# Seven rotating PSUM banks in the input stage, with all four tiles modulated ahead of the query norms and two weight groups split on GpSimd

## The diff under test

The rotation of the input stage goes over seven banks instead of six, in both layers. ScalarE and VectorE now do the stats and the modulation of tiles 2 and 3 ahead of any `squares` and `gqa_rows`; ScalarE casts the high parts of D behind the modulation of tile 3 and ahead of `squares(0)`. In layer 0 the low parts of F and D go from VectorE to GpSimd; VectorE waits for them before the low parts of A.

```diff
--- before.py
+++ after.py
@@ -153,8 +153,8 @@
     order = []
     turn = [0]
 
-    def rotate(key):
-        order.append((key, turn[0] % 6))
+    def rotate(key, of=6):
+        order.append((key, turn[0] % of))
         turn[0] += 1
 
     def mods(place):
@@ -169,14 +169,14 @@
         for t, what in LAYER_START:
             if what == "tr1":
                 for half in range(2):
-                    rotate(("tr1", l, t, half))
+                    rotate(("tr1", l, t, half), 7)
             else:
                 if t == 0 and l == 0:
                     order.append((("modT", 0), 7))
-                rotate(("F", l, t))
+                rotate(("F", l, t), 7)
         for n, key in enumerate(in_products(l)):
             if key[0] != "F":
-                rotate(key)
+                rotate(key, 7)
             if l == 0:
                 mods(("in", n))
         units = head_units(l)
@@ -1167,20 +1167,12 @@
                 if l == 0:
                     act.wait_ge(lam_dots, 1)
                     act.activation(stat[:, 52:56], stat[:, 48:52], ACT.Exp).then_inc(lam_exp, 1)
-                if l == 0:
-                    for t in range(2, TILES):
-                        stats(t)
-                        squares(t - 2)
-                        modulated(t)
-                    high_parts("D")
-                else:
-                    stats(2)
-                    modulated(2)
-                    stats(3)
-                    squares(0)
-                    high_parts("D")
-                    modulated(3)
-                    squares(1)
+                for t in range(2, TILES):
+                    stats(t)
+                    modulated(t)
+                high_parts("D")
+                squares(0)
+                squares(1)
                 for t in range(2, TILES):
                     squares(t)
                 high_parts("A")
@@ -1526,28 +1518,19 @@
                     mod_rows(0, 0, 0)
                     mod_columns(0)
                 modulated(0)
-                if l == 0:
-                    low_parts(dve, l, "F")
                 modulated(1)
                 if l == 0:
                     lambdas()
-                if l == 0:
-                    for t in range(2, TILES):
-                        first_norm(t)
-                        gqa_rows(t - 2)
-                        modulated(t)
-                else:
-                    first_norm(2)
-                    modulated(2)
-                    first_norm(3)
-                    gqa_rows(0)
-                    modulated(3)
-                    gqa_rows(1)
-                if LOW_BY_VECTOR[l]:
-                    low_parts(dve, l, "D")
+                for t in range(2, TILES):
+                    first_norm(t)
+                    modulated(t)
+                gqa_rows(0)
+                gqa_rows(1)
                 for t in range(2, TILES):
                     gqa_rows(t)
                 if LOW_BY_VECTOR[l]:
+
+                    dve.wait_ge(w_split[l], 4)
                     low_parts(dve, l, "A")
 
                 for t in range(TILES):
@@ -1893,6 +1876,7 @@
                 nt = query_tiles(l)
 
                 if l == 0:
+                    low_parts(pool, l, "F")
                     pool.wait_ge(mod_done, 1)
                     pool.wait_ge(lam_dots, 1)
                 else:
@@ -1906,9 +1890,8 @@
                         src = bass.AP(a.tensor, a.offset, [[1, 64], [128, 24], [1, 64]])
                         pool.dma_start(win[64 * half:64 * half + 64, q, :, :, :].rearrange("p r h c -> p (r h) c"),
                                        src).then_inc(ga_in[2][l], 16)
-                if not LOW_BY_VECTOR[l]:
-                    for g in IN_ITEMS[1:]:
-                        low_parts(pool, l, g)
+                for g in "D" if LOW_BY_VECTOR[l] else IN_ITEMS[1:]:
+                    low_parts(pool, l, g)
                 if l == 0:
                     mod_load(1)
                     mod_store(1)
```

## The computation

```python
h  = rms_norm(x,  norm_attn[l]) * (1.0 + sc1)  + sh1        # 256 latent tokens
hc = rms_norm(xc, norm_attn[l]) * (1.0 + csc1) + csh1       # 256 context tokens
qa, ka, va, qb, kb, vb, qc, kc, vc = split_proj(h @ w_in)   # w_in is 1024 x 2560
...
q = apply_rope(rms_norm(split_heads(qc, GQA_Q_HEADS), q_norm), cos_c, sin_c)
k = apply_rope(rms_norm(split_heads(kc, GQA_KV_HEADS), k_norm), cos_c, sin_c)
...
q1, q2, k1, k2 = [apply_rope(t, cos_b, sin_b) for t in (q1, q2, k1, k2)]
```

## Baseline

| | us |
|---|---|
| median of 3 runs | 1369.07 (1368.25 to 1374.71) |
| the profiled execution's own time | 1369.37 |
| its span | 1367.6 |
| TensorE matmuls busy | 1073.1 (78%) |
| VectorE busy | 502.0 (37%) |
| ScalarE busy | 359.6 (26%) |
| GpSimd busy | 101.7 (7%) |
| 50 to 200 us: TensorE idle before products of L802, ended by VectorE's low parts (L564) | 18.1, in 3 waits |
| 50 to 200 us: TensorE idle before transposes of L809, ended by VectorE releasing D's banks (L1563) | 3.6, in 2 waits |

### One profiled run, no edit

One profiled execution on the slowest core, in us unless ns is written; L12 is line 12 of the kernel. 1 busy time (PEld: TensorE's weight loads), 2 busy tenths in 40 slices (PEclk: granted clock), 3 DMA queues, 4 the chain that ended last, 5 costly groups with the idle time before them and its releaser, 6 DMA issues.

```text
span 1367.6 us, 27808 instructions
## 1 busy us (share of the span) xinstructions
PE 1073.1 (78%) x11134; PEld 691.7 (51%) x11134; DVE 502.0 (37%) x939; ACT 359.6 (26%) x764; POOL 101.7 (7%) x96
## 2 busy tenths in 40 slices
PE   2688879988896498979989158899984798989880
PEld 0466666544443254545555147796642454545440
DVE  0661313665345132223323464116824222322223
ACT  1431203555412021112111451205731111111111
POOL 2100000000100200000000223420001000000001
PEclk9899989999998699999999667999996899999995
DMA  9977566862655589998997542219006699999953
GB/s 289 294 199 209 193 260 206 316 238 95 193 210 215 209 338 336 399 367 345 389 360 280 183 109 77 63 62 327 29 3 275 260 390 381 390 384 384 388 222 104
DMA packets 89289, 340.87 MB, mean 249 GB/s; under 512 B 13722, under 2 KB 50664, under 8 KB 66662
## 3 DMA queue, kind: packets, MB, share of 16 engines
q1 hardware_dynamic: 61478, 292.98, 58.3%
q0 software_dynamic: 9568, 25.94, 6.0%
q10 hardware_dynamic: 18144, 20.47, 4.7%
HBM read 313.23 MB, written 26.13 MB: 248 GB/s over the span
## 4 chain that ended last, share of the span: by engine, by line
PE 41%; DMA 29%; DVE 12%; issue 6%; ACTq 5%; ACT 4%; POOL 1%; SPq 1%; DVEq 0%; POOLq 0%
DMA big<-hbuf 20%; PE bank L802 9%; PE bank L891 6%; PE bank L938 5%; PE bank L800 5%; ACTq L1316 4%; PE bank L880 3%; DMA ring<-in_w_mod_dram 3%; PE bank L922 3%; PE bank L773 3%; PE bank L755 3%; PE bank L841 2%; DMA h_t<-in_w_up_dram 2%; DMA ring<-in_w_up_dram 2%; PE bank L904 1%
## 5 line engine op out<-in xcount | busy, mean ns | idle before, releaser
L938 PE MATMUL bank<-ring,big 128*32 128x256 f32 x3520 | 250.4, 399 | 8.3 <-DMA h_t<-in_w_up_dram 3.2
L938 PEld LDWEIGHTS bank<-ring,big 128*32 128x32 f32 x3520 | 130.8, 115 | 87.3 <-issue 23.5
L802 PE MATMUL bank<-ring_parts,h_t_parts 128*128 128x384 f32 (+3 forms) x512 | 151.1, 375 | 29.6 <-DVE ring_parts L564 18.1
L1799 DVE COPY big<-big 32x1024 f32 (+1 forms) x78 | 85.6, 1098 | 109.2 <-issue 50.9
L802 PEld LDWEIGHTS bank<-ring_parts,h_t_parts 128*128 128x128 f32 x512 | 101.6, 207 | 43.9 <-issue 29.4
L1809 DVE TENSOR_TENSOR big<-big,bank 64x256 f32<-64x256 f32 x74 | 31.3, 423 | 243.2 <-ACT big L1305 243.2
L922 PE MATMUL bank<-ring,big 128*32 128x256 f32 x1760 | 109.9, 392 | 0.0
L1305 ACT ACT_TABLE_LOAD x37 | 47.5, 1283 | 230.4 <-issue 197.2
L904 PE MATMUL bank<-cst,big 32*128 32x32 f32 x608 | 51.8, 225 | 57.7 <-DVE big L1799 57.6
L802 PE MATMUL bank<-ring_parts 128*128 128x384 f32 (+3 forms) x256 | 95.4, 373 | 0.0
L773 PE MATMUL bank<-cst,h_tok 128*128 128x128 f32 x368 | 57.1, 301 | 46.5 <-ACT h_tok L1113 31.7
(11 more groups left out here) (212 smaller groups left out, 1346.3 us busy)
## 6 DMA issues: line engine op xcount, KB each, us to landing
ring<-in_w_mod_dram SPq DMA_DIRECT2D x24, 2048.0 KB, 9.9
ring<-in_w_gate_dram SPq DMA_DIRECT2D x24, 2048.0 KB, 18.7
ring<-in_w_up_dram SPq DMA_DIRECT2D x24, 2048.0 KB, 16.3
ring<-in_w_down_dram SPq DMA_DIRECT2D x24, 2048.0 KB, 14.1
big<-hbuf ACTq DMA_DIRECT2D x82, 128.0 KB, 11.7
hbuf<-big ACTq DMA_DIRECT2D x296, 32.0 KB, 8.1
ring<-in_w_in_dram SPq DMA_DIRECT2D x6, 1536.0 KB, 9.5
hbuf<-zeros SPq DMA_DIRECT2D x3, 2816.0 KB, 24.4
```

The lines of the kernel that those rows point to most:

```text
L802: mm = pe.matmul(dst[:, lo:n], h[:, k, i * P:(i + 1) * P], w[:, k, lo:n], **flags)
L938: mm = pe.matmul(gu[32 * j:32 * j + 32, 0:256], hgt[:, k, :], w[:, k, 256 * (j % 2):256 * (j % 2) + 256], start=(k == 0), stop=(k == KD - ...
L1799: dve.tensor_copy(hg[0:BLOCK, :].rearrange("r (k p) -> r k p", k=KD), hg_ring[0:BLOCK, at].rearrange(by_row, k=KD)).then_inc(hg_ready[l], 1)
```

## Expected

TensorE's strictly ordered queue was taken to bound the input stage. Layer 0's later F3 (7 to 9 us) and 2 us back from transposes were carried as 8 us, layer 1 about zero: 1377 us, range 1368 to 1385.

## On the chip

The edit hardly moved the run time (+0.42%).

The changed kernel takes 1374.48 us (median of 20 runs, 1367.23 to 1378.83) against 1369.28 us (median of 20, 1363.81 to 1376.38) for the kernel before: a ratio of 1.0042, 95% interval 1.0024 to 1.006. It is slower by 0.42%, about 5 us. The span of its profiled execution is 1375.6 us, from a run of 1377.41 us.

A forecast was written before the change was run, and what follows sets the result against it.

The forecast's parts named there:

- The direction and the time: Whole kernel: 1377 us, 1368 to 1385 eight times in 10; slower by over 0.5% had chance 0.54.
- the case that came: Whole kernel: time within 0.5% of the kernel before, chance 0.35.
- The bank of F3: Layer 0 input stage: F3 waits for the first query norm, starting at 87 to 90 us instead of 80.2.
- The casts: Layer 0, ScalarE: 3.7 us of group D casts after tile 3's modulation, which ends near 78, so until 81.7 us.
- The norm: Layer 0, VectorE: first query norm takes 5.0 us, plus about 2 for its sum stretched by GpSimd.
- The first product, F0, later by 2 to 3 us: Layer 0: F low parts on GpSimd take longer, so F0 starts and ends 2 to 3 us later.
- The cost of layer 0: Layer 0 input stage: later F3 puts 7 to 9 us on the path; 8 us carried.
- Two microseconds from the transposes of D's rows: Layer 0 input stage: transposes of D's rotated rows get banks without waiting, worth 2 us.
- Layer 1 at about zero: Layer 1 input stage: F2 starts 7 us earlier, near 813, but F3 at 827 against 826: about zero.
- the norm's delay by GpSimd: Layer 1, first query norm ahead of F3: the same chain as layer 0, about 2 us of stretching.
- The other side, 1365 us, by later waits for weights: Input stage: later weight waits absorb late D products, layer 1 keeps part of 7 us; 1365 us, no separate chance.
- The 18.1 us named for it: Input stage: TensorE's later waits for weights, put at 18.1 us behind group C and E splits.

## Afterwards

### Why the prediction was right in its direction and where its steps missed

**The main cause.** The input stage is counted from the first modulation in layer 0, and from the first transpose in layer 1, to the first scores matmul. In the new order the fourth product of the first weight group, F3, gets the PSUM bank of the first, F0 (turn 11 of seven banks is bank 4 again), which is free only when the first query norm has ended, and the change puts this norm behind the modulation of all tiles and behind a ScalarE cast. TensorE stood still for 10.11 us ahead of F3 in layer 0 and for 10.08 us in layer 1, and in layer 0 F3 started 42.05 us into the stage instead of 33.7. With one bank left out of the turn ahead of F3, so that it gets a free one, and nothing else changed, the kernel took 1365.8 us (0.9983 of the kernel before), where the whole change took 1374.5 us (1.0042). The second cause, as large, is the work given to GpSimd in layer 0: with the subtractions of the low parts back on VectorE and F3's bank left as changed the kernel took 1365.3 us (0.9974). With both undone it took 1359.7 us (0.9936). The two meet in one wait, since GpSimd stretches the very norm that F3 waits for (9.5 us instead of 5.0). With F3 in a free bank the subtractions on GpSimd still cost 6 us (1365.8 against 1359.7); how much of that comes from the later first product and how much from VectorE's held operations the runs don't separate.

**The direction and the time.** 1377 us were forecast, with 1368 to 1385 us around it; 1374.5 us were measured. The largest chance, 0.54, went to slower by over 0.5%, but the kernel is slower by 0.42%, so the case that came had been given 0.35. That the size came so near is partly luck: the two input stages lost 12.6 us in the profiles, where 8 were forecast, and the experts' stretch of layer 0, which the change doesn't touch, gave back 3.7 in its profile by a higher granted clock (0.96 against 0.94).

**The bank of F3.** The forecast read from the plan of the banks that F3 would wait for the first query norm, and put F3 at 87 to 90 us, with terms that add up to 89.3; it started at 87.67. The mechanism held. Its terms did not each hold. The casts were put at 78 to 81.7 us and ran from 73.78 to 77.50, as ScalarE was done with tile 3 4 us sooner than assumed. The norm was put at 5.0 us plus 2 for one operation stretched by GpSimd, the last sum of its rotation, and took 9.5: this sum (L1507) ran at its usual 0.69 us, while the product with the gains (L1496) took 3.62 instead of 0.57 and a small scaling (L1486) 1.61. So 4.3 us too late a start and 2.5 us too short a norm offset each other in part; that F3 fell into the range is luck in this respect.

**The first product, F0, later by 2 to 3 us,** since GpSimd takes longer over the low parts of its weights. Measured 2.3 us (8.76 instead of 6.43 us into the stage). The step held. VectorE's cast and subtraction of tile 1 were held as forecast, 4.10 and 5.46 us instead of 0.43 and 1.22.

**The cost of layer 0.** 8 us were carried, 7 to 9 for the later F3 with 2 to come back; the stage grew by 9.6 us (181.0 instead of 171.4). F3 started 8.3 us later into it. Left out was TensorE's clock, which the wait costs too: of the 9.6 us, 6.67 are more idle time and 2.95 more busy time, for the same 672 matmul records. F3 ran its first matmul in 0.77 us where it took 0.50 before, and the stretch behind the wait shows a granted clock of 0.70 in the mean; it begins at 0.50, the level of 1.2 GHz. Between F3 and group A, the third weight group, TensorE was busy for 34.3 us instead of 31.8, so 2.5 us of the 2.95 lie right behind the wait:

```profile
77.50:87.67 10.17, 0.06 (x1) 0.03 (x1) 9.06 (x11) 1.18 (x3) 7.96 (x3) 0.62 0.13 45
87.67:97.40 9.73, 9.73 (x31) 7.79 (x32) 7.67 (x17) 1.50 (x4) 0.00 (x0) 0.70 0.06 16
```

```profile
80.21:100.00 19.79, 19.79 (x94) 14.96 (x95) 12.71 (x16) 3.88 (x5) 0.00 (x0) 1.00 0.70 189
```

The first two are windows of the changed kernel, the wait and what follows it, and the last is what follows F3's start in the kernel before; the columns are window, length, busy us and count of PE, PEld, DVE, ACT and POOL, then the granted clock, DMA share and GB/s. In the old order the clock stood at 1.00, the level of 2.4 GHz, before and after F3's start. The Trainium skill, in "TensorE: Matmul & The Clock Gate", section "What's actually happening", says that the half clock is the default state and that activity lifts it; the trace agrees, as the clock fell while TensorE stood idle and came back only behind the wait, while TensorE worked.

**Two microseconds from the transposes of D's rows** (D is the second weight group; with seven banks they find one free sooner). The waits there fell from 4.8 to 3.0 us, so 1.8. So the step held in layer 0. But alone in the old order they took the kernel to 1362.1 us, 0.9945 of its time before (0.9909 to 0.998). The profiles show 2.9 and 0.8 us of it in the two stages, one execution each; the rest lies within the interval and stays open. So the change contained a gain which its own order then spent.

**Layer 1 at about zero.** This step failed. The forecast let the third product, F2, start 7 us earlier, which it did (6.9 us), and put F3 at 827 us, 1 us behind the kernel before. Counted from the same first transpose F3 came 2.8 us late, and the stage took 146.5 us instead of 143.5. The mis-sized term is the norm's delay by GpSimd: 2 us were given to it, and it was 4.5: 1.4 in the small scaling (L1486) and 3.05 in the product with the gains (L1496). With F3 in a free bank and nothing else changed the stage took 141.6 us, so in these single profiles the wait for the bank costs 4.9 us here; without it the stage is 1.9 us shorter than before, of which seven banks in the old order show 0.8.

**The other side, 1365 us, by later waits for weights.** The thought was that a late F3 would be absorbed, as TensorE waits for later weight groups anyway. It did not come. The 18.1 us named for it were also misread: 6.76 of them are the wait of F0 for its own low parts, and only 11.3 lie behind the groups C and E. Group E, the last, still waited 8.94 us for its low parts, 8.77 before, at a point 9.5 us later in the stage: the loads in front of it are themselves issued when F3, the last product of D and later products end (the load behind F3 went out at 96.17 instead of 86.02 us), so the wait moved along and absorbed nothing.

### What to carry to other kernels

When a rotation of buffers gets another length or another order, write out for each turn who held the buffer before and what releases it: here 11 mod 7 gave F3 back the bank whose reader had just been put last, and one skipped turn took 0.6% off the changed kernel (1374.5 to 1365.8 us). Work moved to an idle GpSimd isn't free for VectorE: look at which VectorE operations will run beside it, and whether the next wait of TensorE hangs on them. A wait also costs behind itself, when TensorE comes out of it at the lower clock: 2.5 us in layer 0 here, beside the 10.11 us of the wait. And try the parts of a change by themselves: the seven banks alone gained about as much (1362.1 against 1368.3 us) as the whole change lost.

### What the runs showed of the hardware

A VectorE operation that met a running subtraction of GpSimd was not slowed in proportion but held to its end: the 128x384 product with the gains took 3.62 us instead of 0.57 and ended at 85.20, GpSimd's pair at 84.77; the 128x1024 subtraction took 5.46 instead of 1.22 and ended at 60.01, GpSimd's pair at 58.93. Even a scaling of 128x8 was held (1.61 instead of 0.17 us). Operations with an input in a PSUM bank kept their time beside a subtraction: the product with the norm's reciprocals (L1490) its 0.69 us, and in layer 1 of the kernel before the first product of the rotation (L1404 there), which began just ahead of GpSimd's pair (814.96 to 824.42) and ran on beside it:

```profile
814.88 0.69 DVE L1404 TENSOR_TENSOR h_tok<-bank,cst 128x512 f32<-128x512 f32 x1
```

So did the reduction over 128x512 (0.69 us). GpSimd was not visibly slower for it: its pairs took 9.01 and 9.20 us there, and a pair of 128x1536 in layer 1, with VectorE idle, 6.95, which scaled by the size is 9.3. The Trainium skill, in "SBUF — State Buffer", section "SBUF: two separate sides", calls the port pair that the two engines share "an **exclusive lock**, not a bandwidth split", held for the whole instruction by whichever starts first; for VectorE it names operations with two SBUF inputs and those in a two-port mode. The trace agrees for the product and the subtraction, which have two SBUF inputs; in which mode the cast and the scaling ran no run shows.
